# The refinement of a two-column reciprocal root on VectorE: four one-column tensor_scalar instructions become three two-column tensor instructions

## What was changed

The square of r, its product with v, and the last multiply-add are done for both columns at once. The three instructions read all their tensors from SBUF; the four before them read one tensor of one column and took the others as per-partition scalars. The two new links in the chain are waits of VectorE on its own semaphore, one more than before.

```diff
                 dve.wait_ge(squares, rooted(j))
                 ch.link(nc.vector.reciprocal(r, r))
-                for i in range(2):
-                    ins = nc.vector.tensor_scalar(t[:, i:i + 1], r[:, i:i + 1], r[:, i:i + 1], v[:, i:i + 1], ALU.mult, ALU.mult)
-                ch.link(ins)
-                for i in range(2):
-                    ins = nc.vector.tensor_scalar(r[:, i:i + 1], t[:, i:i + 1], 1.5, r[:, i:i + 1], ALU.add, ALU.mult)
-                ins.then_inc(r_set, 1)
+                ch.link(nc.vector.tensor_tensor(t, r, r, ALU.mult))
+                ch.link(nc.vector.tensor_tensor(t, t, v, ALU.mult))
+                nc.vector.scalar_tensor_tensor(out=r, in0=t, scalar=1.5, in1=r, op0=ALU.add, op1=ALU.mult).then_inc(r_set, 1)
```

## The computation

```python
def rmsnorm(x, w):
    xf = x.astype(jnp.float32)
    y = xf * lax.rsqrt(jnp.mean(xf * xf, axis=-1, keepdims=True) + RMS_EPS)
    return (y * w.astype(jnp.float32)).astype(x.dtype)

h = rmsnorm(x, norm_w) @ w_in
# ... differential, sliding-window and sparse attention on parts of h ...
return x + jnp.concatenate([ya, yb, yc], axis=-1) @ w_out
```

## The kernel as it stood

| what | before |
|---|---|
| median of three runs | 772.75 us (772.57 to 774.58) |
| profiled execution | 772.57 us, span 770.6 us |
| TensorE, VectorE, ScalarE, GpSimd busy | 94%, 71%, 55%, 25% |
| chain that ended last: TensorE, VectorE, ScalarE | 58%, 15%, 14% |
| L593, eight instructions, each | 265 to 274 ns |
| L596, eight instructions, each | 203 to 216 ns |
| L589, four instructions, each | 154 to 2380 ns, median 1797 ns |
| L580, a 128x1024 low part | 1.21 us (at 56.44 us) to 3.02 us (at 41.46 us) |

### Its profile

One profiled execution on the slowest core, in us unless ns is written; L12 is line 12 of the kernel. 1 busy time (PEld: TensorE's weight loads), 2 busy tenths in 40 slices (PEclk: granted clock), 3 DMA queues, 4 the chain that ended last, 5 costly groups with the idle time before them and its releaser, 6 DMA issues.

```text
span 770.6 us, 15601 instructions
## 1 busy us (share of the span) xinstructions
PE 726.2 (94%) x5980; PEld 625.1 (81%) x5980; DVE 543.6 (71%) x1263; ACT 420.8 (55%) x982; POOL 189.7 (25%) x118
## 2 busy tenths in 40 slices
PE   4999999999999999889999998989999999899996
PEld 4999878687777777668888886978999999788885
DVE  4796222044888888967779997998999999934232
ACT  5774122013566656657733333878999999722211
POOL 2674000000000000000143343416276552122120
PEclk9999999999999999999999999999999999999999
DMA  8620548165135621143154323300003101143331
GB/s 330 204 82 27 195 133 230 51 186 166 54 90 134 171 81 56 55 127 108 56 135 117 111 69 89 80 2 2 2 3 111 57 3 57 64 155 119 129 109 55
DMA packets 34090, 77.13 MB, mean 100 GB/s; under 512 B 5472, under 2 KB 14048, under 8 KB 33376
## 3 DMA queue, kind: packets, MB, share of 16 engines
q1 hardware_dynamic: 34016, 76.13, 32.6%
HBM read 57.77 MB, written 18.35 MB: 99 GB/s over the span
## 4 chain that ended last, share of the span: by engine, by line
PE 58%; DVE 15%; ACT 14%; issue 8%; DMA 4%; POOL 1%; SPq 1%; ACTq 0%; DVEq 0%; POOLq 0%
ACT n_probs L1783 5%; ACT n_probsT_high L1793 4%; DVE n_probs L1846 4%; PE o_acc L2224 3%; PE o_acc L2223 3%; PE o_acc L2222 3%; PE a_projected L199 3%; PE a_projected L201 3%; PE a_projected L200 3%; PE nat L823 3%; PE s_projected L199 3%; PE features L809 2%; PE s_projected L201 2%; PE s_projected L200 2%; PE n_turned L865 2%
## 5 line engine op out<-in xcount | busy, mean ns | idle before, releaser
L1783 ACT ACTIVATE n_probs<-n_probs,n_negated_max 128x640 f32<-128x640 f32 (+7 forms) x128 | 94.9, 741 | 18.3 <-DVE n_negated_max L1846 17.4
L1855 DVE SCALAR_TENSOR_TENSOR n_probsT_low<-n_turned,n_probsT_high 128x512 f16<-128x512 f32 (+3 forms) x192 | 94.4, 520 | 14.3 <-ACT n_probsT_high L1793 11.8
L183 POOL TENSOR_TENSOR w_and_keys_low<-w_raw,w_and_keys_high 128x1024 fp32r<-128x1024 f32 x6 | 15.0, 2503 | 290.6 <-ACT w_and_keys_high L168 290.4
L865 PE MATMUL n_turned<-identity,n_probs 128*128 128x128 f32 x528 | 81.8, 280 | 3.5 <-ACT n_probs L1783 2.8
L1793 ACT ACTIVATE n_probsT_high<-n_turned 128x512 f16<-128x512 f32 (+3 forms) x192 | 81.0, 457 | 4.6 <-PE n_turned L865 4.0
L1994 PE MATMUL n_scores<-w_and_keys_high,stacks 128*128 128x256 f32 (+2 forms) x192 | 74.4, 388 | 4.4 <-DVE n_negated_max L1846 4.3
L865 PEld LDWEIGHTS n_turned<-identity,n_probs 128*128 128x128 f32 x528 | 61.5, 143 | 12.4 <-ACT n_probs L1783 9.2
L1995 PE MATMUL n_scores<-w_and_keys_low,stacks 128*128 128x256 f32 (+2 forms) x192 | 61.6, 332 | 0.0
L199 PE MATMUL a_projected<-xT_high,w_and_keys_high 128*128 128x512 f32 x144 | 57.4, 398 | 0.9 <-ACT staged L208 0.7
L201 PE MATMUL a_projected<-xT_high,w_and_keys_low 128*128 128x512 f32 x144 | 56.4, 392 | 0.0
L200 PE MATMUL a_projected<-xT_low,w_and_keys_high 128*128 128x512 f32 x144 | 56.4, 391 | 0.0
(11 more groups left out here) (289 smaller groups left out, 2142.0 us busy)
## 6 DMA issues: line engine op xcount, KB each, us to landing
w_raw<-in_w_feat SPq DMA_DIRECT2D x23, 512.0 KB, 4.0
weights_then_b_and_s_raw<-features SPq DMA_DIRECT2D x30, 256.0 KB, 4.7
stacks<-a_parts SPq DMA_DIRECT2D x48, 128.0 KB, 3.9
features<-staged SPq DMA_DIRECT2D x22, 256.0 KB, 4.3
branches_b_c<-in_x SPq DMA_DIRECT2D x8, 512.0 KB, 4.3
silu_gates<-staged SPq DMA_DIRECT2D x16, 256.0 KB, 2.0
gatesT<-silu_gates SPq DMA_DIRECT2D x8, 512.0 KB, 5.5
keys_and_w_out_raw<-in_w_out SPq DMA_DIRECT2D x4, 1024.0 KB, 5.1
```

What stands on the lines that cost most here:

```text
L865: mm = nc.tensor.transpose(dst[:, j, :], src[:, c:c + P], ident[:, :])
L1783: nc.scalar.activation(pr[:, n % PS, 0:w], pr[:, n % PS, 0:w], ACT.Exp, scale=-1.0, bias=nmax[:, hb % 4, qt:qt + 1], accum_out=sums[:, hb ...
L1855: nc.vector.scalar_tensor_tensor(out=ptl[:, g % GS, 0:k, :], in0=tp[g % TS][:, 0:k, :], scalar=PSCALE, in1=pth[:, g % GS, 0:k, :], op0=ALU ...
```

## A guess before measuring

VectorE's chain up to the third round, then TensorE's matmuls to about 76 us, bound the start phase. Third round 3.9 us plus second 0.5, less 0.5 from TensorE, gave 3.9 us later: 776.6 us, range 774.0 to 779.6.

## Measured

The kernel now needs 0.81% more time.

The changed kernel takes 778.63 us (median of five runs, 777.36 to 780.52) where the kernel before took 773.72 us in the same comparison; over all executions the ratio is 1.0081, with a 95% interval of 1.0055 to 1.0106. On 772.75 us that is 6.3 us more (4.3 to 8.2). Over all 30 executions of the changed kernel the median is 779.49 us (776.67 to 783.94). The profiled execution is the quickest of them: 776.67 us, span 774.6 us.

A forecast was written before the change was run, and what follows sets the result against it.

The forecast's parts named there:

- The cause: VectorE, third round: products with two SBUF inputs wait for running GpSimd multiplies, the first 2.2 us, the second 1.9 us.
- A piece of evidence read wrongly: VectorE beside GpSimd: L589's 1.86 us and a subtraction's 2.78 instead of 1.21 us were taken to show two-input instructions waiting.
- Which round: Start phase: third round costs the chain 3.9 us, second about 0.5 us, first and fourth nothing, GpSimd being idle there.
- TensorE may take back about 0.5 us: Last term of the sum, for TensorE in the start phase: it may recover about 0.5 us of the chain's delay.
- The strongest other way: VectorE's rounds: short two-column instructions slip between GpSimd's multiplies without waiting, each round 0.1 to 0.2 us shorter, 772.5 us.

## Looking back

### Why the prediction had the direction and the cause, and the amount too small

The prediction was 776.6 us, about 3.9 us more than before; the kernel became slower by a ratio of 1.0081 (1.0055 to 1.0106), 4.3 to 8.2 us. The predicted ratio, 1.0050, lies just below that.

- **The cause.** Forecast: the new two-column products read two tensors from SBUF, so each waits out one multiply of GpSimd, whatever its size. Right, and this is the main cause of the measured loss: in the third of the four rounds the two products took 2.21 and 1.82 us instead of 0.16, each ending within 0.01 us of a GpSimd multiply. With one operand of each moved to PSUM (their results too, at the price of one more reciprocal), they took 0.17 us and the kernel 772.76 us against 772.59 before.
- **A piece of evidence read wrongly.** Forecast: that two-input instructions wait was taken from two rows, and the first, the 1.86 us of the instruction that scales the summed squares (L589), does not show it: it reads one tensor from SBUF and two constants. The second, a subtraction of two SBUF tensors that ended 1.08 us after a GpSimd multiply, does. That L589 waits too, and still did with the products' operands in PSUM (1.86 us), is a fact of its own whose reason no run shows; the change left L589 as it was.
- **Which round.** Forecast: the third costs 3.9 us, since TensorE waits there for VectorE; the second leaves 0.5 us, the others nothing. In the main right: the second shifted the chain by 0.35 us, and the third added 3.43 us, together 3.78 where 4.4 were forecast. The third round's two waits were 4.03 us, near the 4.1 forecast, but what they stand in for is 0.80 us of old instructions against 0.16 of the last new one, and the sum took off only 0.2. With the new form in the third round alone, the start phase (from the second round to its last low part) grew by 4.86 us in the traces, with it in the other three by 0.44, and with it in all four by 5.36. That the fourth round would stay clear was wrong (its last instruction took 2.32 us), but TensorE needed that rstd later.
- **The step that failed.** Forecast: "TensorE may take back about 0.5 us", a term for which the prediction named no row. TensorE took nothing back and lost 1.5 us more. That its wait would grow from 0.85 to over 4 us follows from the sum, but what such a wait does to TensorE itself was left out: the granted clock stood at 0.57 from 52 to 56 us, and matmuls of 408 columns started every 0.34 us instead of every 0.19. With 32 matmuls of no use put into the wait, the rstd came just as late, the clock stayed at 1.00, and the start phase was 1.43 us shorter; the kernel took 1.0058 times the time of before (1.0039 to 1.0077). With both terms as measured the sum is 3.78 + 1.5 = 5.3 us instead of 3.9, a ratio of 1.007, inside the interval. This term was wrong by 2.0 us, and the 0.6 us too much in the rounds made up for part of it; so much of the forecast's nearness is luck.
- **The strongest other way** (two-column instructions slip in between the multiplies and do not wait, so that each round is 0.1 to 0.2 us shorter) did not happen: the new instructions ran in 0.16 us only where GpSimd was idle, as all three did in the first round.

What stays open is about 1 us between the 5.3 us of the start phase and the 6.3 us of the ratio's centre. It is inside the interval, and no trace holds it: the only one of the changed kernel is of its quickest execution, 4.0 us longer than the profiled one of before. The clock of later stages differs between executions (0.98 before and 0.93 with the operands in PSUM at 400 to 500 us), but that this is the missing microsecond is not shown.

### What to carry to other kernels

Before making small column-wise VectorE instructions into fewer two-tensor ones, look at what GpSimd runs beside them: in this kernel per-partition scalars, or one operand in PSUM, kept a 0.17 us instruction at 0.17 us, and a second SBUF tensor made it 2 us. An instruction with a single SBUF tensor is not safe for that alone: the scaling of the summed squares, one tensor and two constants, took 1.86 us as well. Count each such instruction of a dependent chain as one whole GpSimd instruction wherever GpSimd has one running or ready, then see whether TensorE's wait behind it grows, and add the low clock after it if it does (here 1.5 us for a wait of 4.3 us). Don't expect half of the waits to cost half: with the square alone as a two-tensor product, a rstd that came 1.2 us earlier let GpSimd go ahead of a VectorE subtraction, and the kernel took 1.0119 times the time of before (1.0087 to 1.0152) where the whole change took 1.0081 (1.0055 to 1.0106).

### What was not expected of the hardware

- Between two VectorE instructions that follow each other by 0.04 us, GpSimd's next multiply got in, in the second round and in the third (in the third the square, L592, ended at 50.19 and the product behind it, L593, started at 50.22, yet it ran until 52.04, with GpSimd's multiply ending at 52.03). While GpSimd has work ready, a chain of short instructions pays per instruction, not once.
- Useless matmuls in TensorE's wait made the start phase 1.43 us shorter, though the rstd came no earlier: the clock behind the wait was 1.00 instead of 0.57 (one trace each).
- With only the square as a two-tensor product, one of the two waits, the start phase grew by 6.99 us instead of 5.36. The low clock behind TensorE's shorter wait (3.45 us instead of 4.29) lasted longer, up to 58.3 us instead of 55.6.
